# PEER gate stage: every eighth group of four tokens more has its second one-hot built on ScalarE instead of VectorE

**Profiler page.** How to read it: one execution, slowest core, us unless ns; L and a number is a source line. 1 busy time by engine, 2 the same in 40 slices (tenths; PEclk the granted TensorE clock), 3 DMA queues, 4 the chain that set the end, 5 groups by cost and what they waited for, 6 DMA issues and landing times.

```text
span 2801.4 us, 36291 instructions
## 1 busy us (share of the span) xinstructions
PE 2691.6 (96%) x13797; PEld 2305.9 (82%) x13797; DVE 1864.0 (67%) x3497; ACT 1153.3 (41%) x1833; POOL 565.3 (20%) x426
## 2 busy tenths in 40 slices
PE   8999999989999899999999999999999999999997
PEld 6777878878877899999998888888888756788886
DVE  3335656756555677876996888888988585544434
ACT  5544342342222545445995333333332455423222
POOL 0122220220000478875000111111110033000000
PEclk9999999999999999999999999999999999999999
DMA  4111201002653478775768998898986211222220
GB/s 166 53 53 63 89 31 46 31 2 107 230 203 143 149 279 299 280 261 201 260 256 304 347 343 327 332 348 326 346 331 245 92 61 46 84 105 91 91 105 31
DMA packets 141213, 501.15 MB, mean 179 GB/s; under 512 B 13256, under 2 KB 66928, under 8 KB 111472
## 3 DMA queue, kind: packets, MB, share of 16 engines
q1 hardware_dynamic: 122608, 364.60, 36.4%
q0 software_dynamic: 18432, 134.23, 12.1%
HBM read 450.53 MB, written 48.25 MB: 178 GB/s over the span
## 4 chain that ended last, share of the span: by engine, by line
PE 78%; DVE 13%; ACT 3%; DMA 3%; issue 2%; POOL 1%; SPq 0%; DVEq 0%; ACTq 0%; POOLq 0%
PE bank L247 21%; PE bank L249 21%; PE bank L248 21%; DVE HA L2130 3%; DVE xn L1534 2%; DMA w_raw<-in_w_in_dram 1%; PE bank L1119 1%; DVE HO L2127 1%; PE bank L1109 1%; PE bank L742 1%; PE bank L1125 1%; PE bank L2640 1%; DVE uhl L1660 1%; DVE whl L243 1%; ACT whl L237 1%
## 5 line engine op out<-in xcount | busy, mean ns | idle before, releaser
L247 PE MATMUL bank<-HH,uhl 128*128 128x384 f32 x1024 | 345.4, 337 | 1.9 <-POOL uhl L1660 1.9
L249 PE MATMUL bank<-HH,uhl 128*128 128x384 f32 x1024 | 342.8, 335 | 0.0
L248 PE MATMUL bank<-HL,uhl 128*128 128x384 f32 x1024 | 342.4, 334 | 0.0
L247 PE MATMUL bank<-vhl,awhl 128*128 128x512 f32 x768 | 300.4, 391 | 10.2 <-DVE awhl L2374 9.2
L1716 POOL DMA_INDIRECT gs<-in_uv_dram,idx x128 | 155.2, 1212 | 752.6 <-DVE x L1741 475.0
L248 PE MATMUL bank<-vhl,awhl 128*128 128x512 f32 x768 | 300.1, 391 | 0.0
L249 PE MATMUL bank<-vhl,awhl 128*128 128x512 f32 x768 | 299.7, 390 | 0.0
L2314 ACT ACTIVATE vhl<-vraw 128x1024 fp32r<-128x1024 f32 x128 | 135.7, 1061 | 319.3 <-PE bank L249 265.9
L1660 POOL TENSOR_TENSOR uhl<-ur,uhl 128x1024 fp32r<-128x1024 f32 x69 | 168.1, 2447 | 319.8 <-ACT uhl L1654 319.5
L243 DVE TENSOR_TENSOR whl<-w_raw,whl 128x2048 fp32r<-128x2048 f32 x49 | 114.1, 2328 | 162.1 <-ACT whl L237 162.1
L247 PE MATMUL bank<-HH,whl 128*128 128x512 f32 x528 | 213.1, 404 | 4.2 <-DVE whl L243 4.2
(11 more groups left out here) (428 smaller groups left out, 6126.2 us busy)
## 6 DMA issues: line engine op xcount, KB each, us to landing
ur<-in_peer_u_dram SPq DMA_DIRECT2D x128, 512.0 KB
vraw<-in_peer_v_dram SPq DMA_DIRECT2D x128, 512.0 KB
w_raw<-in_w_in_dram SPq DMA_DIRECT2D x36, 1024.0 KB, 4.9
xn<-in_ada_rows_dram SPq DMA_DIRECT2D x48, 512.0 KB, 4.6
g_scratch<-stg SPq DMA_DIRECT2D x12, 2048.0 KB
gti<-g_scratch SPq DMA_DIRECT2D x16, 1536.0 KB, 11.6
wf_raw<-in_f_w_in_dram SPq DMA_DIRECT2D x22, 1024.0 KB, 4.8
act_scratch<-ag SPq DMA_DIRECT2D x96, 192.0 KB
```

The lines of the kernel that those rows point to most:

```text
L247: e.matmul(out, l[0], r[0], start=start, stop=False)
L248: e.matmul(out, l[0], r[1], start=False, stop=False)
L249: return e.matmul(out, l[1], r[0], start=False, stop=stop)
```

**Starting point.**

- time, median of 3 runs (range): 2803.18 us (2799.2 to 2807.58)
- profiled execution: its own time, its span: 2803.18 us, 2801.4 us
- busy over the span: TensorE / VectorE / ScalarE / GpSimd: 96% / 67% / 41% / 20%
- chain that ended last, by engine: PE 78%, DVE 13%, ACT 3%, DMA 3%
- of it in the gate stage's helpers: DVE HA L2130 3%, DVE HO L2127 1%
- first and last start of the gate products (PE, L2157): 1315.0 and 1499.4 us
- DVE comparisons for HO (L2127): 72
- ACT squares (L2141) and relu (L2144) for HO: 96 and 24

**Reference program.**

```python
e1 = jnp.take_along_axis(i1, c // PEER_TOPK, axis=-1)
e2 = jnp.take_along_axis(i2, c % PEER_TOPK, axis=-1)
expert = e1 * PEER_N_KEYS + e2
gate = jax.nn.softmax(vals, axis=-1)
...
u = u_tab[eb]
act = jax.nn.gelu(jnp.einsum('td,ted->te', hb, u), approximate=False)
v = v_tab[eb]
return jnp.einsum('te,ted->td', gb * act, v)
```

**Patch.** The rule that says which engine writes `HO` now names ScalarE for the groups 0, 3 and 6 of every eight, where it named 0 and 4: 36 of the 96 groups, where it was 24. VectorE writes the other 60, where it was 72. The buffers, the order of the products and the evictions stay.

```diff
     def second_by(q):
-        return GT[1 if q % 8 in (0, 4) else 2]
+        return GT[1 if q % 8 in (0, 3, 6) else 2]
```

**After the run.** The edit cost 0.53% of the run time.

The changed kernel takes 2820.38 us (median of 6 runs, 2815.47 to 2821.26) against 2806.01 us of the kernel before (6 runs, 2799.2 to 2808.22): a ratio of 1.0053, 95% interval 1.0042 to 1.0063. It is slower by 14.4 us, outside the range of the prediction.

A forecast was written before the change was run, and what follows sets the result against it. The prediction took TensorE to bound the gate stage before and ScalarE after: 22.2 us of added one-hots less 17.4 us of slack leaves 4.8 us, and 2803.2 + 4.8 is about 2808 us, range 2800 to 2816.

The forecast's parts named there:

- TensorE bounds the stage: Gate stage: products of four groups plus the "up" product repeat every 7.74 us; 24 periods are 185.8 us, the whole stage.
- Taking 12 comparisons from VectorE saves nothing: Gate stage: 12 comparisons of 0.69 us, 8.3 us, leave VectorE but count as nothing, since TensorE's 185.8 us stay.
- The added work fills ScalarE's 17.4 us of waits and 4.8 us are left over: Gate stage: 22.2 us of added one-hots minus 17.4 us of waits for "up" products leaves 4.8 us; ScalarE becomes the bound.
- Eight groups in 15.9 us, bound by ScalarE: Gate stage: two consecutive periods would take about 15.9 us, paced by ScalarE, where TensorE needs 15.5.
- The term for the 12 added one-hots, 22.2 us: Gate stage, ScalarE: each added one-hot holds it 1.85 us, so 12 are 22.2 us.
- The slow case, 2817 us: Gate stage: if half of ScalarE's 17.4 us slack is lost, the excess is 13.5 us and the time 2817 us.

**Why the prediction missed.**

**Main cause.** The change made the kernel 14.4 us slower because it put group 6's one-hot at a bad place in ScalarE's program, not because ScalarE got more work. After each second "up" product ScalarE evicts the bank with GELU, splits the next weight and writes the one-hot of group 6, in this order: ready 3.3 us after the eviction starts (1411.43 to 1414.70). TensorE needs it after three groups, 2.6 us after it began them at 1411.17, and so starts group 6, and the "up" product behind it, 1.05 us late. The stretch from one GELU eviction to the next, a half of eight groups, took 8.81 us there instead of 7.74: 1.07 us, 12 times, is 12.8 us, and the stage grew by 13.4. With the same 36 one-hots on ScalarE and only group 6's taken ahead of the GELU eviction, the kernel took 2808.11 us, 2.4 above the kernel before. With the one-hots of groups 2 and 6, both at that place and no more of them than before, it took 2829.41 us, 23.7 above.

**TensorE bounds the stage: right.** Four groups and an "up" product took 7.74 us before, and after the change again in the halves without such a wait, where VectorE stood 1.67 us for TensorE.

**Taking 12 comparisons from VectorE saves nothing: right.** VectorE was busy 6.1 us less, and its waits for TensorE, 14.9 us, took the place. In the profile before, four fifths of the stage's chain run through VectorE, which was as full as TensorE; but the 7.74 us that stayed when VectorE had to wait show that TensorE alone needs them.

**The added work fills ScalarE's 17.4 us of waits and 4.8 us are left over: wrong, and this is the step that failed.** It subtracted a sum of waits from a sum of work, as if work could run in any wait. In these traces ScalarE runs its instructions in the order of its program, and the one-hot of group 6 did not run in the wait: the wait stands ahead of the GELU eviction, for the end of the "up" product, and the one-hot stands behind it, where TensorE is already on the way to it. After the change ScalarE still waited 9.9 us for the "up" product, so only 7.5 of the 17.4 were filled; its busy time rose by 20.9 us, and the 13.4 that did not fit are what the stage grew by. With group 6's one-hot ahead of the eviction the waits fell to 1.6 us. The Trainium skill's page "TensorE: Matmul & The Clock Gate", section "Architectural detail: the array is 16× 32×32, not 1× 128×128", says that ScalarE's queue is strictly first in, first out; the trace agrees: the one-hot's squares start at 1412.77, when the split of 1411.82 is about done, though the group that had used its buffer was multiplied before 1407.2.

**Eight groups in 15.9 us, bound by ScalarE: right as a mechanism, too large.** Where the order did not cost, with group 6's one-hot ahead of the eviction, four fifths of the stage's chain of waits ran through ScalarE, and eight groups took 15.60 us against TensorE's 15.48. The stage grew by 1.4 us and the kernel by 2.4, where the forecast was 4.8; the interval of that ratio, 0.9999 to 1.0018, also holds no loss at all. The term for the 12 added one-hots, 22.2 us, was too large: ScalarE's busy time rose by 18.1 us there (182.03 against 163.94).

**The slow case, 2817 us, because the one-hots of groups 6 and 8 fall between the same two "up" products: near in time, wrong in its reason.** After the change ScalarE has indeed no gap in the halves with groups 6 and 8, and its waits stay in the others, so the 13.5 us of this case came close to the stage's 13.4. But sharing a half is not what costs. With two one-hots in one half, but group 6's not behind the eviction, the halves of ScalarE were 6.99 and 8.61 us and the loss was gone. With one in each half, both behind the eviction, ScalarE idled 1.7 us in the halves read and each still took 8.83 us. That ScalarE's work in the half with groups 6 and 8 fills the same 8.8 us is a coincidence, and to that extent the number was luck. The four banks let a long half and a short one even out; they do not help where TensorE waits for an operand. The case was given too small a weight, and the range ended at 2816.

What the runs leave open: how the wait divides between the eviction and the split ahead of the one-hot, since neither was moved alone.

**What to carry to other kernels.**

Slack of an engine that works in order is a place in its program, not a sum: before work is added, look up what stands ahead of it there, when that is released, and how soon the consumer comes. Here a one-hot of 1.83 us was nearly free one place ahead of an eviction that waits for TensorE, and cost 1.07 us just behind it. The Trainium skill's page "Perfetto Trace Analysis", section "Optimization Strategy", advises to find the gaps of the engine that one is optimizing and the instruction that ends each; here that wait list of TensorE (11 new waits put down to ScalarE's one-hot) named the cause, while ScalarE's busy time did not: it was 166.23 us in the slowest variant, with groups 2 and 6, and 182.03 in the one that was nearly as fast as the kernel before, with group 6's one-hot taken early.

**What was not expected of the hardware.**

A stop of TensorE can cost more than its listed wait. The wait of 0.82 us put the next group 1.05 us behind the pace of an unbroken row, since in a row the recorded end of one product reaches 0.24 us past the start of the next. Nothing was lost after the stop: the "up" product came 0.88 us behind the group, as in a row (0.87). So TensorE's idle time grew by 10.2 us (0.3 to 10.5) in a stage that grew by 13.4. And VectorE, which by its busy time (183.54 of 184.4 us) looked as much the bound of the stage as TensorE, was not: after the change it stood 1.67 us in a half that took 7.74 us as before.
